# Moving layer 1's adaLN modulation from GpSimd in the attention stage to VectorE in layer 0's expert loop

**Trace summary.** One profiled execution on the slowest core, in us unless ns is written; L12 is line 12 of the kernel. 1 busy time (PEld: TensorE's weight loads), 2 busy tenths in 40 slices (PEclk: granted clock), 3 DMA queues, 4 the chain that ended last, 5 costly groups with the idle time before them and its releaser, 6 DMA issues. The chain is left out here.

```text
span 3838.2 us, 61763 instructions
## 1 busy us (share of the span) xinstructions
PE 3328.2 (87%) x24360; PEld 3170.1 (83%) x24360; DVE 1857.8 (48%) x2724; ACT 760.3 (20%) x1770; POOL 863.6 (22%) x722
## 2 busy tenths in 40 slices
PE   5778877887779499999999999634999999999995
PEld 2778777886767399999999999523999999999995
DVE  4877687768756633232332323478332332323323
ACT  3334442443342000101001010211001001010011
POOL 2764466436501000000100001151000101001011
PEclk8899989988989699999999999766999999999997
DMA  5222112211123388786887867125886887868873
GB/s 190 58 69 64 53 54 73 65 49 54 57 97 130 135 306 280 244 295 234 296 280 244 293 234 265 56 77 182 276 294 233 296 272 253 293 234 295 273 252 123
DMA packets 409424, 722.27 MB, mean 188 GB/s; under 512 B 16737, under 2 KB 320514, under 8 KB 409378
## 3 DMA queue, kind: packets, MB, share of 16 engines
q1 hardware_dynamic: 388770, 669.12, 50.3%
q0 software_dynamic: 11616, 38.94, 4.0%
q10 hardware_dynamic: 8992, 13.63, 1.2%
HBM read 673.40 MB, written 48.23 MB: 188 GB/s over the span
## 5 line engine op out<-in xcount | busy, mean ns | idle before, releaser
L1470 PE MATMUL bank<-ex_xT,ring 128*128 128x144 f32 x11264 | 1389.1, 286 | 5.6 <-issue 2.8
L1470 PEld LDWEIGHTS bank<-ex_xT,ring 128*128 128x128 f32 x11264 | 1385.4, 190 | 6.4 <-issue 5.8
L1487 PE MATMUL bank<-ex_hid,ring 128*128 128x144 f32 x5632 | 698.5, 287 | 0.0
L1487 PEld LDWEIGHTS bank<-ex_hid,ring 128*128 128x128 f32 x5632 | 691.6, 190 | 0.9
L1426 POOL DMA_INDIRECT xres_lat<-ex_ye,ex_si x32 | 52.0, 1625 | 1747.8 <-ACT ex_ye L1524 1747.8
L1571 DVE TENSOR_SCALAR ex_yeC<-bank,valC 16x512 f32<-16x512 f32 x64 | 44.7, 734 | 668.2 <-PE bank L1500 668.2
L1559 DVE TENSOR_SCALAR ex_t<-ex_ge 128x432 f32<-128x432 f32 (+1 forms) x128 | 46.9, 366 | 662.3 <-ACT ex_ge L1510 662.3
L1560 DVE RECIPROCAL ex_t<-ex_t 128x432 f32<-128x432 f32 (+1 forms) x128 | 336.4, 2628 | 4.5
L1510 ACT ACTIVATE ex_ge<-bank 128x432 f32<-128x432 f32 (+1 forms) x128 | 64.0, 500 | 1305.6 <-PE bank L1470 1305.6
L1518 ACT ACTIVATE ex_yT<-bank,modc 128x128 f32<-128x128 f32 x256 | 95.3, 372 | 767.6 <-PE bank L1487 767.6
L894 DVE TENSOR_REDUCE nm<-bank 128x1 f32<-128x1152 f32 x144 | 176.6, 1234 | 119.4 <-PE bank L661 119.4
(11 more groups left out here) (224 smaller groups left out, 3995.1 us busy)
## 6 DMA issues: line engine op xcount, KB each, us to landing
ring<-in_expert_w_gate SPq DMA_DIRECT2D x96, 1536.0 KB, 8.6
ring<-in_expert_w_up SPq DMA_DIRECT2D x96, 1536.0 KB, 12.3
ring<-in_expert_w_down SPq DMA_DIRECT2D x96, 1536.0 KB, 12.1
ring<-in_expert_w_gate SPq DMA_DIRECT2D x32, 1024.0 KB
ring<-in_expert_w_up SPq DMA_DIRECT2D x32, 1024.0 KB, 8.6
ring<-in_expert_w_down SPq DMA_DIRECT2D x32, 1024.0 KB, 18.4
wmB<-in_w_mod SPq DMA_DIRECT2D x64, 384.0 KB, 3.3
wraw<-in_attn_wqkv SPq DMA_DIRECT2D x64, 192.0 KB, 2.9
```

What stands on the lines that cost most here:

```text
L1470: last = nc.tensor.matmul(bank[:, banks[j % 2], f * CAP:(f + 1) * CAP], wv[:, c, f * P:(f + 1) * P], xT[:, c], start=(c == 0), stop=(c == ...
L1487: last = nc.tensor.matmul(bank[:, YB[m // 3], (m % 3) * CAP:(m % 3 + 1) * CAP], wv[:, q, m * P:(m + 1) * P], hid[:, f], start=(f == 0), st ...
```

**Timings so far.**

| | us |
|---|---|
| median of 3 runs | 3848.12 (3842.67 to 3848.12) |
| span of the profiled execution, first to last instruction | 3838.2 |
| setup and norm, and first loads | 0 to 81.5 |
| attention, from the first qkv matmul | 81.5 to 1101.1 |
| mixer and routing, layer 0 | 1101.1 to 1341.0 |
| experts, layer 0 | 1341.0 to 2440.6 |
| pooling, mixer and routing, layer 1 | 2440.6 to 2664 |
| experts, layer 1 and final norm | 2664 to 3838.2 |

**Reference program.**

```python
def modulation(cvec, w, b):                      # w_mod[l]: (1024, 6144)
    m = jax.nn.silu(cvec) @ w + b
    return jnp.split(m, 6, axis=-1)
for l in range(DEPTH):                           # DEPTH = 2
    sp1, cp1, gp1, sp2, cp2, gp2 = modulation(c_ctx, w_mod[l], b_mod[l])
    ss1, cs1, gs1, ss2, cs2, gs2 = modulation(c[:, None, :], w_mod[l], b_mod[l])
    ...                                          # attention (l = 0) or pooling (l = 1)
    fp = expert_choice_ffn(...); fs = expert_choice_ffn(...)
```

**Change tried.** POOL's `modulate`, SP's `load_wmB`, the tiles `wmB` and `prod` and the second half of `acc` go out of the attention stage, whose column sums fall from 20 to 8 per head. Layer 0's expert loop gets them instead, 384 columns (`MC` = 3 blocks) for each of its 16 experts. SP loads two halves of four chunks each per expert (`load_mod`), DVE runs 4 chunks x 2 conditions after piece 0 and again after piece 1 (`modulate(e, i)`), PE makes six column sums ahead of output block m == 6 (`sums(e)`), into PSUM bank GB[0], and DVE adds the bias at the end of the expert. PE waits for that (`modc_ok`) at the start of the next expert. Layer 1's expert loop is as before.

```diff
@@ attention
-                    def load_wmB(h):
-
-                        for i in range(DC):
-                            sp.wait_ge(S["wmB_used"], DC * h + i + 1)
-                            sp.dma_start(wmB[:, i % 2], wmodB[:, i, bass.ds(h * MB, MB)]).then_inc(wmB_in[i % 2], 16)
...
                         load_w(h + 1, 0)
                         load_w(h + 1, 1)
-                        load_wmB(h)
                         store_kv(h)
...
                     with pool.Fori(0, H - 1) as h:
-                        modulate(h)
                         pool.wait_ge(S["qkv_mm"], TT * h + TT)
                         for i in range(4):
                             split(i, 64 * h + 96 + 32 * (i // 2), 4 * h + 5 + i)
-                    modulate(H - 1)
...
-                    SUMS = 2 * (MA + MB) // P
+                    SUMS = 2 * MA // P
...
                             if n == TT:
-                                sums(h, 0, 8)
-                            if n == TT + 1:
-                                sums(h, 8, SUMS)
+                                sums(h, 0, SUMS)
@@ experts, SP
+                    def load_mod(e, i):
+
+                        w = a["w_mod"][layer + 1].rearrange("(c p) n -> p c n", p=P)
+                        sp.dma_start(wmn[:, i], w[:, i * (DC // 2):(i + 1) * (DC // 2), bass.ds(e * (MC * P), MC * P)]
+                                     ).then_inc(wmn_in[i], 16)
+
                     sp.wait_ge(S["xe_in"], 32)
                     for i in range(RING_EARLY[layer], 12):
                         dst, src = ring_source(layer, 0, i)
                         sp.dma_start(dst, src).then_inc(ring_in[i], 16)
+                    if next_mod:
+                        for i in range(2):
+                            load_mod(0, i)
                     with sp.Fori(1, E) as e:
                         for j in range(NJ):
                             sp.wait_ge(S["up_mm"], NJ * e - NJ + j + 1)
...
+                            if next_mod and j >= 2:
+                                sp.wait_ge(S["wmn_used"], 2 * e - 3 + j)
+                                load_mod(e, j - 2)
@@ experts, PE
+                    def sums(e):
+
+                        pe.wait_ge(S["macc_ok"], DC * e + DC)
+                        for i in range(2 * MC):
+                            last = nc.tensor.matmul(bank[:, GB[0], i:i + 1], macc[:, i % 2, (i // 2) * P:(i // 2 + 1) * P],
+                                                    ones[:, 0:1], start=True, stop=True)
+                        last.then_inc(S["modcol_mm"], 1)
...
                         pe.wait_ge(S["xT_ok"], 3 * e + 3)
+                        if next_mod:
+                            pe.wait_ge(S["modc_ok"], e + 1)
...
                         for m in range(DC):
-                            if m == 0:
-                                pass
+                            if next_mod and m == 6:
+                                sums(e)
@@ experts, DVE
+                    def modulate(e, i):
+
+                        dve.wait_ge(wmn_in[i], 16 * e + 16)
+                        for k in range(DC // 2):
+                            c = i * (DC // 2) + k
+                            if c:
+                                dve.wait_ge(S["macc_ok"], DC * e + c)
+                            for cond in range(2):
+                                dst, s = macc[:, cond], silu[:, cond, c:c + 1]
+                                last = (nc.vector.scalar_tensor_tensor(dst, wmn[:, i, k], s, dst, ALU.mult, ALU.add) if c
+                                        else nc.vector.tensor_scalar(dst, wmn[:, i, k], s, None, ALU.mult))
+                            last.then_inc(S["macc_ok"], 1)
+                        dve.wait_ge(S["macc_ok"], DC * e + DC * (i + 1) // 2)
+                        dve.sem_inc(S["wmn_used"], 1)
...
                                                     bank[:, UB[j % 2], 0:n], ALU.mult).then_inc(S["hid_ok"], 1)
+                            if next_mod and j < 2:
+                                modulate(e, j)
                         adaln(e + 1)
+                        if next_mod:
+                            dve.wait_ge(S["modcol_mm"], e + 1)
+                            nc.vector.tensor_tensor(modc[:, bass.ds(SECT + MC * e, MC), :],
+                                                    bank[:, GB[0], 0:2 * MC].rearrange("p (n s) -> p n s", s=2),
+                                                    bmod2[:, bass.ds(SECT + MC * e, MC), :], ALU.add).then_inc(S["modc_ok"], 1)
```

More of the change, by code:

```diff
@@ L433, in attention @@
             with Stage() as st:
-                MA, MB = 4 * D // H, 6 * D // H
+                MA = 4 * D // H
                 ctab, off = sb("ctab", [P, LT, VD], off)
@@ L440, in attention @@
                 wmA, off = sb("wmA", [P, 2, MA], off)
-                wmB, off = sb("wmB", [P, 2, MB], off)
-                prod, off = sb("prod", [P, MB], off)
-                acc, off = sb("acc", [P, 2, MA + MB], off)
+                acc, off = sb("acc", [P, 2, MA], off)
                 qs, off = sb("qs", [P, 2, 2, N_TOK], off, F32R)
@@ L462, in attention @@
                 for n in ("tab_in kc_in vc_in kv_out o_out qkv_mm v_done rot_done rot_T qk_evac S_mm hi_ok lo_ok "
-                          "mx_done exp_done comb_step a_done aT_mm PT_ok pv_mm o_evac wmA_used wmB_used prod_ok "
+                          "mx_done exp_done comb_step a_done aT_mm PT_ok pv_mm o_evac wmA_used "
                           "modcol_mm modc_done rope_part w_hi w_lo").split():
@@ L467, in attention @@
                 wmA_in = [sem(st, f"at_wmA_in{i}") for i in range(2)]
-                wmB_in = [sem(st, f"at_wmB_in{i}") for i in range(2)]
                 block = st.enter_context(nc.Block())
@@ L932, in _ @@
                                 rotate(h, LAST)
-                        dve.wait_ge(S["modcol_mm"], h + 2)
-                        for first, n, lo in ((2 * DC + MA // P * h, MA // P, 0), (SECT + MB // P * h, MB // P, MA // P)):
-                            last = nc.vector.tensor_tensor(modc[:, bass.ds(first, n), :],
-                                                           bank[:, 1, 2 * lo:2 * (lo + n)].rearrange("p (n s) -> p n s", s=2),
-                                                           bmod2[:, bass.ds(first, n), :], ALU.add)
-                        last.then_inc(S["modc_done"], 1)
+                        dve.wait_ge(S["modcol_mm"], h + 1)
+                        first, n = 2 * DC + MA // P * h, MA // P
+                        nc.vector.tensor_tensor(modc[:, bass.ds(first, n), :],
+                                                bank[:, 1, 0:2 * n].rearrange("p (n s) -> p n s", s=2),
+                                                bmod2[:, bass.ds(first, n), :], ALU.add).then_inc(S["modc_done"], 1)
         def mixer_and_route(layer, pT, off):
@@ L1369, in experts @@
                 si, off = sb(f"ex_si{layer}", [P, 2], off, U32)
+                next_mod = layer + 1 < LAYERS
+                MC = SECT // E
+                if next_mod:
+                    wmn, off = sb("ex_wmn", [P, 2, DC // 2, MC * P], off)
+                    macc, off = sb("ex_macc", [P, 2, MC * P], off)
                 assert off <= nc.sbuf_usable_end, off
@@ L1372, in experts @@
                 for n in ("xe_in xeT_mm xT_ok gate_mm up_mm exp_ok hid_step hid_ok y_mm yT_ok yT_mm ye_ok yeC_ok ye_read yeC_read ye_free gidx0_ok gidx_ok "
-                          "sidx_ok xe_free").split():
+                          "sidx_ok xe_free wmn_used macc_ok modcol_mm modc_ok").split():
                     S[n] = sem(st, f"ex{layer}_" + n)
+                wmn_in = [sem(st, f"ex{layer}_wmn_in{i}") for i in range(2)]
                 scat = sem(st, f"ex{layer}_scattered")
@@ L1533, in _ @@
                     dve.wait_ge(S["hid_ok"], 2)
+                    dve.sem_inc(S["modc_ok"], 1)
+                    def modulate(e, i):
[11 more added lines that the diff above has]
+                        dve.sem_inc(S["wmn_used"], 1)
                     def adaln(n):
```

4 lines of the change are left out of this document (1 added, 3 removed).

**Predicted.** In attention POOL was taken to pace DVE and DVE to pace PE; PE bounds the expert loop. 191 us won less 21 lost gives 170 off the 3838.2 us span, 3668, plus 9.9: 3678 us, range 3655 to 3720.

**After the run.** Faster: a run takes 4.6% less time than it did.

The changed kernel takes **3666.97 us** (median; 3664.96 to 3670.01) beside 3845.39 us of the kernel before on the same chip: a ratio of 0.9539, 95% interval 0.9524 to 0.9554, 178 us less. The forecast was 3678 us, 11 us more. The profiled execution took 3665.42 us with a span of 3663.6.

A forecast was written before the change was run, and what follows sets the result against it.

The forecast's parts named there:

- Part 1: Attention without POOL's modulation: DVE no longer slowed, 164 us from the turns and 14 us before the scores.
- Part 2: Each attention head's end: 12 fewer column sums win 1.6 of 2.6 us, 13 us in eight heads, between 8 and 16.
- Without them L690 waits instead ...: Head's end: without the sums, the last matmuls L690 wait for two ACT copies, to about 464.3, winning 1.6 us.
- the 9.9 us that the forecast put around the span: Outside the profiled span: the median run's 3848.1 us less the span of 3838.2, added to 3668 us.
- Part 3: Layer 0's expert loop: six sums per expert on PE, unhidden, 1.3 us each expert, 21 us lost.
- Part 4: Expert loop: 16 multiply-adds per expert on DVE fit its gaps of 5.8 us; zero cost, bound 0 to 5 us.
- Part 5: Expert loop: 32 loads of 0.79 MB on SP's queue cost zero; in expert 0 DVE stands 11 us, bound 6 us.
- The wmA load: Rival in attention: the load becomes the bound, each microsecond of landing from 6.5 us on costing up to 56 us: 3734; chance 0.05.
- DVE's work in the loop: Rival in the expert loop: DVE's added 9.3 us per expert is not hidden, 149 us come back: 3827; chance 0.05.
- DVE didn't stay slow without POOL: Rival in attention, here denied: something else stretches DVE's L887 and L877, part 1's 178 us vanish: 3880; chance 0.05.

The follow-up runs named there:

- run 1: Kernel before, without POOL's multiplications and additions of layer 1's modulation; loads, waits and the 20 column sums per head stay: 3672.17 us.
- run 2: Changed kernel with idle POOL work in attention: two-input multiplications and additions 3883.40 us, memsets 3665.89 us, one-input constant multiplications 3677.05 us.
- run 3: Changed kernel with 12 additional column sums per head put back at the head's end, results unused: 3696.01 us.
- run 5: Changed kernel with three separate expert-loop edits: without the six sums 3643.57 us, without layer 1's modulation 3642.36 us, every multiply-add done twice 3678.67 us.
- run 4: Changed kernel with 12 more such products on PE in the middle of each head, results unused: 3701.89 us.
- run 6: Changed kernel with the high part of POOL's weight split as a one-input multiplication by a constant: 3648.99 us.

**Why the prediction was right, and where it was off.**

**Part 1** (POOL's arithmetic; 164 + 14 = 178 us) held: run 1 gives 176.7, and turns stand where the working put them. That the two numbers meet so closely is part luck. Without POOL's arithmetic tile 0's matmuls take 47.8 us over the eight heads instead of 42.4, because the clock falls there in six heads instead of three; the rest of the stage gave 182.0. Its premise, that a DVE free of POOL's reads is as quick in every head as it was in the first tiles of head 0, is shown from both sides by run 1 (taken away) and run 2 (put back). The Trainium skill, SBUF — State Buffer, section Who interferes with whom, has a VectorE instruction with two SBUF inputs contend with a GpSimd instruction that reads SBUF and not with one that only writes it. The runs under 2 agree: 2135 ns beside reading with two inputs, 746 beside memsets; beside one-input reading 955, which the rule, without degrees, doesn't tell.

**Part 2** (12 sums per head; 13 us, between 8 and 16) is the term that was mis-sized: runs 1 and 3 give 23 to 24 us. Its 1.6 us per head for the sums themselves was nearly right: 1.9, 15 us in all. The step that failed is "Without them L690 waits instead ...", which ended the account at L690: what came behind the sums, ten matmuls at the lower clock in most heads of runs 1 and 3, was not looked at; with 9.4 us in run 1 and 7.8 in run 3 it is about what is missing. It could have been read before: in the kernel before, tile 0's qkv matmuls took 4.25 to 4.28 us in heads 2, 3, 4 and 7, and 5.82 to 5.86 in heads 1, 5 and 6.

**The 11 us between forecast and result** are no single term. Attention gave 8.7 us more than foretold: 4.3 of them in tile 0, which lost its three slow heads, and most of the rest between the scores and the next head. The expert loop, the two stages of mixer and routing, and the rest took back 4.1, so the profiled span came out 4.6 us below the forecast's 3668. The other 6.5 us are the 9.9 us that the forecast put around the span. The changed kernel's median lies 3.4 us above its profiled span, and its profiled execution only 1.8. The profiled execution of the kernel before must then have taken about 3840 us, well under that kernel's median, and most of the 9.9 us was this difference.

**Part 3** (sums in the expert loop; 21 us, 1.3 us per expert) held: 21.6 us in run "without the sums", 22.2 between the stages, and 1.26 us from the sums to the next matmul of PE:

```profile
1206.03 1.40 PE L1419 MATMUL bank<-ones,ex_macc 128*128 128x1 f32 x12
1207.29 1.96 PE L1471 MATMUL bank<-ex_hid,ring 128*128 128x144 f32 x14
```

Here no low clock follows: from expert 0's first microseconds on, the loop has 1.00 to its end. These are 12 such instructions where the head's end had 24. The changed kernel's own 16 at a head's end are not followed by it either: tile 0 takes 4.27 to 4.29 us in heads 1 to 7. What makes the difference isn't settled, as no run put 24 into this loop.

**Part 4** (multiply-adds; 0, bound 5) held. DVE in a later expert of the changed kernel:

```profile
1227.66 0.74 DVE L1530 TENSOR_SCALAR ex_macc<-ex_wmn,silu 128x384 f32<-128x384 f32 x2
1228.44 3.51 DVE L1529 SCALAR_TENSOR_TENSOR ex_macc<-ex_wmn,silu,ex_macc 128x384 f32<-128x384 f32 x6
1233.51 0.39 DVE L1559 TENSOR_SCALAR ex_t<-ex_ge 128x432 f32<-128x432 f32 x1 [1.55 <-ACT ex_ge L1494]
...
1239.33 4.69 DVE L1529 SCALAR_TENSOR_TENSOR ex_macc<-ex_wmn,silu,ex_macc 128x384 f32<-128x384 f32 x8
```

The halves take 4.3 and 4.7 us (4.4 and 4.9 foretold), and DVE still waits 1.55 us for ACT behind them: the gap of 5.77 us was filled, not overrun.

**Part 5** (loads; 0, bound 6) held, the exception in expert 0 to the microsecond:

```profile
1168.84 0.75 DVE L1530 TENSOR_SCALAR ex_macc<-ex_wmn,silu 128x384 f32<-128x384 f32 x2 [11.04 <-DMA ex_wmn<-in_w_mod]
```

DVE waits 11.04 us for the first half, 11 foretold, and PE doesn't stop. The doubled multiply-adds of run 5 show how little was left: 9.3 us more of DVE work there and PE stands three times, 7 us in all.

**The rivals.** The wmA load bound nothing: it still lands in 2.6 to 3.6 us, and DVE has no idle time on it. DVE's work in the loop isn't on the path (run 5). DVE didn't stay slow without POOL (run 1).

**What to carry to other kernels.**

A second engine that takes work off a busy one can cost more than it takes, when the instructions of both read two inputs from SBUF. In attention DVE ran for 257 us more beside POOL than without it (767.4 and 510.7), and in the expert loop it does POOL's whole work in 140. So compare the duration of one and the same instruction with the helper idle and at work, before counting its busy time as free. Work belongs in the stage whose limiting engine doesn't have to do it; here DVE's part was free in a loop bound by PE, and only what PE itself had to do was paid. And the account of an edit on PE doesn't end with the instructions that go: look at the granted clock of the matmuls behind them.

**What the runs showed of the hardware that was not expected.**

- Runs of one-column matmuls (24 instructions, 2.6 us) are often followed by the lower clock even with PE busy without a gap: 0.51 for 3.5 us behind the head's end, in five heads of seven (run 3) and six of seven (run 1), and 0.61 to 0.62 over 4.4 us in mid-head, in four heads of eight (run 4). Why not in the others was not settled.
- POOL's memsets (256 of 1.60 us) leave DVE's two-input instructions at 746 ns; its one-input multiplications stretch them to 955, its two-input work to 2135. Why the one-input ones sometimes cost 0.57 us (run 2) and sometimes nothing (the difference in run 6, which began 1.04 us after POOL's instruction instead of 0.24) was not settled.
- On POOL the constant multiplication of 128 x 768 takes 2174 ns, longer than the two-input product with a broadcast one (1622 ns), and is still the better choice beside a busy DVE.
